# A delta-rule scan with its triangular inverses worked out on VectorE ahead of the chain

**Trace summary.** How to read it: one execution, slowest core, us unless ns; L and a number is a source line. 1 busy time by engine, 2 the same in 40 slices (tenths; PEclk the granted TensorE clock), 3 DMA queues, 4 the chain that set the end, 5 groups by cost and what they waited for, 6 DMA issues and landing times. The chain is left out here.

```text
span 1961.6 us, 23883 instructions
## 1 busy us (share of the span) xinstructions
PE 1739.0 (89%) x9058; PEld 1166.4 (59%) x9058; DVE 696.4 (36%) x1410; ACT 405.1 (21%) x865; POOL 213.1 (11%) x368
## 2 busy tenths in 40 slices
PE   6999997788877659999948999999859999999998
PEld 3556675445544436666638888888626666666443
DVE  4110012456554210234645566655664100010233
ACT  4000003455554111021232222222101000000101
POOL 0000001333323310000022111111000000000000
PEclk8999997799999779999969999999959999999999
DMA  9103301400000431110020000000011310000021
GB/s 401 60 1 122 114 5 46 152 12 1 2 1 30 137 99 39 43 43 22 0 35 4 1 0 0 0 0 1 3 38 68 145 51 32 32 32 1 22 86 48
DMA packets 55858, 94.60 MB, mean 48 GB/s; under 512 B 18220, under 2 KB 44245, under 8 KB 51358
## 3 DMA queue, kind: packets, MB, share of 16 engines
q1 hardware_dynamic: 52750, 83.87, 12.4%
q0 software_dynamic: 1824, 5.25, 0.8%
q10 hardware_dynamic: 1200, 4.33, 0.6%
HBM read 85.03 MB, written 12.55 MB: 50 GB/s over the span
## 5 line engine op out<-in xcount | busy, mean ns | idle before, releaser
L47 PE MATMUL ogP<-hT,ow 128*128 128x352 f32 x768 | 231.7, 462 | 10.2 <-DMA oo<-in_w_o 10.2
L47 PE MATMUL gfP<-hT,gw 128*128 128x352 f32 x768 | 230.1, 463 | 5.6 <-DMA gw<-in_w_feat 5.6
L47 PEld LDWEIGHTS ogP<-hT,ow 128*128 128x128 f32 x768 | 146.8, 191 | 93.7 <-DMA oo<-in_w_o 11.7
L47 PEld LDWEIGHTS gfP<-hT,gw 128*128 128x128 f32 x768 | 146.9, 192 | 87.5 <-DMA gw<-in_w_feat 5.8
L47 PE MATMUL frontP<-hT,w 128*128 128x352 f32 x384 | 113.9, 459 | 0.0
L1374 PE MATMUL psA<-x,lt 128*128 128x128 f32 (+1 forms) x784 | 100.0, 281 | 15.1 <-ACT xt L1487 13.3
L1374 PEld LDWEIGHTS psA<-x,lt 128*128 128x128 f32 (+1 forms) x784 | 91.1, 192 | 24.8 <-ACT xt L1487 20.9
L201 PE MATMUL tokP<-xc,hT 128*128 128x404 f32 (+1 forms) x288 | 100.3, 511 | 3.9 <-ACT hT L236 3.9
L47 PEld LDWEIGHTS frontP<-hT,w 128*128 128x128 f32 x384 | 72.9, 190 | 41.1 <-issue 0.7
L1561 DVE TENSOR_TENSOR yy<-psA,lvl 128x512 f32<-128x512 f32 (+1 forms) x98 | 66.3, 682 | 86.9 <-PE psA L1374 86.9
L795 PE MATMUL sP<-zbT,qT 64*128 64x512 f32 (+3 forms) x384 | 80.2, 525 | 14.3 <-DVE nm L902 10.3
(11 more groups left out here) (345 smaller groups left out, 2412.9 us busy)
## 6 DMA issues: line engine op xcount, KB each, us to landing
xc<-in_w_ada SPq DMA_DIRECT2D x4, 2048.0 KB, 19.8
xc<-in_cmp_pool SPq DMA_DIRECT2D x64, 128.0 KB, 2.0
gw<-in_w_feat SPq DMA_DIRECT2D x7, 1024.0 KB, 4.7
...
qkv<-in_x SPq DMA_DIRECT2D x8, 512.0 KB, 3.2
```

What stands on the lines that cost most here:

```text
L47: mm = pe.matmul(out[:, b, 0:TB], w[:, k, ft * P:(ft + 1) * P], x[:, k, b * TB:(b + 1) * TB], start=(k == 0), stop=(k == KT - 1))
```

**Starting point.**

| | us |
|---|---|
| median of 3 runs | 1962.95 (1962.41 to 1964.75) |
| the profiled execution | 1963.21 |
| its span, first to last instruction | 1961.6 |
| TensorE / weight loads / VectorE busy | 1739.0 / 1166.4 / 696.4 |
| ScalarE / GpSimd busy | 405.1 / 213.1 |
| mean granted TensorE clock | 0.941 |

**Reference program.**

```python
decay = exp(where(tri, gc_i - gc_j, -inf))                  # gc: running sum of g
kb = kc * beta
lmat = where(strict, (kb @ kc.T) * decay, 0)
tmat = triangular_solve(eye + lmat, eye)                     # the inverse
u, w = tmat @ (vc * beta), tmat @ (kb * exp(gc))
a_intra = where(tri, (qc @ kc.T) * decay, 0)
def step(s, xs):                                             # over the chunks, in order
    v_new = u_ - w_ @ s
    o = (q_ * exp(g_)) @ s + a_ @ v_new
    s = s * exp(g_last) + (k_ * exp(g_last - g_)).T @ v_new
```

**Modification.** All 8 prompt tiles are prepared first. `lt` now holds the negated lower products of all tiles, `at` goes to a scratch in DRAM and comes back tile by tile. Keys are multiplied by halves of 64 rows, so that `kz` with its zeros goes. Then VectorE gathers the 32x32 diagonal triangles of four tiles (32 matrices, four blocks each: 128 lanes) by 32x32 transposes, one triangle to a partition, and inverts them lane by lane: row by row up to 8x8, then by blocks of 8 and 16, each step a product into `tmp` and a reduction (`dots`). Seven transposes put the results back into `lt` and `x11`. It does so twice, for tiles 0 to 3 and 4 to 7 (`inverses`). TensorE joins the blocks to 64 and 128 with products of 32 and 64 columns (`level_*`), one tile ahead of the chain. The chain has four links, each a group on TensorE and a copy on ScalarE: `right_side` with r, `solve` with v_new, `state` with S, `outputs` with the output; decay of the state and the part of the output from the state are accumulated by products. The sample tile works the same way, with its triangle solved by three sweeps, and its state products use masked keys `kem` that sum over the sequences in PSUM; the scaling of its states is on POOL. The loads of `lvl` are gone.

The core of the diff (lines are shifted left; the old bodies, which the kernel above shows, and the sample part but for its sweeps are left out):

```diff
+for t in range(QT):
+    sp.wait_ge(prep_out, 4 * t + 4)
+    sp.dma_start(atD[t], atw[t % 2]).then_inc(st_a[t % 2], 16)
+for i in range(2):
+    sp.wait_ge(st_a[i], 16 * HB)
+for t in range(QT):
+    if t >= 2:
+        sp.wait_ge(chain_mm, 4 * (t - 2) + 4)
+    sp.dma_start(atr[t % 2][:].rearrange("p h t -> p (h t)"), atD[t]).then_inc(ld_a[t % 2], 16)
...
+for t in range(QT):
+    k, v = heads3(qkv[:, t, 1, :]), heads3(qkv[:, t, 2, :])
+    po.wait_ge(t_done, 4 * QT + t)
+    po.tensor_tensor(heads3(kb1), k, bc(negbeg[:, t, :], P), ALU.mult).then_inc(chain_scaled, 1)
+    po.tensor_tensor(v, v, bc(ab_t[:, t, H:2 * H], P), ALU.mult).then_inc(chain_scaled, 1)
+    po.tensor_tensor(k, k, bc(gex[:, t, 2, :], P), ALU.mult).then_inc(chain_scaled, 1)
+    if t:
+        po.wait_ge(chain_mm, 4 * (t - 1) + 2)
+    po.tensor_tensor(D, ident[:, :].unsqueeze(1).to_broadcast([P, NJ, P]),
+                     eglP[:, t, :].unsqueeze(2).to_broadcast([P, NJ, P]), ALU.mult).then_inc(chain_scaled, 1)
+    if t == HB:
+        po.wait_ge(chain_mm, 4 * HB)
         po.memset(SS[:], 0.0).then_inc(clear, 1)
+    if t == HB + 2:
+        po.wait_ge(sub_done, 2)
+        qs, ks, vs = (heads3(qkv[0:NS, QT, c, :]) for c in range(3))
+        po.tensor_tensor(heads3(kbs[0]), ks, bc(ab_t[0:NS, QT, H:2 * H], NS), ALU.mult).then_inc(smp_kb, 1)
+        po.tensor_tensor(heads3(kbs[1]), ks, bc(negbeg[0:NS, QT, :], NS), ALU.mult).then_inc(smp_kb, 1)
+        po.tensor_tensor(heads3(kbs[2]), qs, bc(gex[0:NS, QT, 0, :], NS), ALU.mult).then_inc(smp_kb, 1)
+        po.tensor_tensor(vs, vs, bc(ab_t[0:NS, QT, H:2 * H], NS), ALU.mult).then_inc(smp_kb, 1)
...
+def kk(t):
+    pe.wait_ge(t_out, 4 * t + 3)
     for a in range(2):
+        if t:
+            pe.wait_ge(prep_out, 4 * (t - 1) + 2 * a + 2)
+        for j in (2 * a, 2 * a + 1):
+            for h2 in range(2):
+                mm = pe.matmul(ps[:, 2 * h2 + a, j % 2 * 256:j % 2 * 256 + 256], kT[t % 2][pair_rows[h2], j, :], kq[t % 2][pair_rows[h2], j, :, :])
+        mm.then_inc(kk_done, 1)
+pe.wait_ge(g_read, 1)
+pe.wait_ge(exp_ready, 1)
+rows(0)
+for t in range(QT):
+    for n in range(4):
+        turn(t, n)
+    if t + 1 < QT:
+        rows(t + 1)
+    kk(t)
...
+def level_y32(t):
+    pe.wait_ge(sub_done, t // HB + 1)
+    if t == 0:
+        pe.wait_ge(t_out, 4 * QT)
+        pe.wait_ge(dec_part, 3 * QT)
+    else:
+        pe.wait_ge(lv_ev, 4 * t)
     for h in range(H):
+        for d in (0, 2):
+            mm = pe.matmul(ps[blk(d + 1), 5 + d // 2, h * B:(h + 1) * B], lt[blk(d), t, h, blk(d + 1)], x11[blk(d), t % HB * H + h, 0:B])
+    mm.then_inc(lv_mm, 1)
+def level_x32(t):
+    pe.wait_ge(lv_ev, 4 * t + 1)
+    for h in range(H):
+        pe.matmul(ps[blk(0), 7, h * B:(h + 1) * B], y32[blk(1), h, :], lt[blk(1), t, h, blk(1)])
+        pe.matmul(ps[blk(1), 7, h * B:(h + 1) * B], lt[blk(1), t, h, blk(1)], y32[blk(1), h, :])
+        mm = pe.matmul(ps[blk(2), 5, h * B:(h + 1) * B], y32[blk(3), h, :], lt[blk(3), t, h, blk(3)])
+    mm.then_inc(lv_mm, 1)
+def level_y64(t):
+    pe.wait_ge(lv_ev, 4 * t + 2)
+    for h in range(H):
+        mm = pe.matmul(ps[HD:P, 6, h * HD:(h + 1) * HD], lt[0:HD, t, h, HD:P], x11[0:HD, t % HB * H + h, :])
+    mm.then_inc(lv_mm, 1)
+def level_x64(t):
+    pe.wait_ge(lv_ev, 4 * t + 3)
+    for h in range(H):
+        mm = pe.matmul(ps[0:HD, 7, h * HD:(h + 1) * HD], y64[HD:P, h, :], lt[HD:P, t, h, HD:P])
+    mm.then_inc(lv_mm, 1)
+def right_side(t):
+    pe.wait_ge(chain_scaled, 4 * t + 2)
+    if t:
+        pe.wait_ge(chain_ev, 4 * (t - 1) + 1)
+    pe.matmul(R, ident[:], qkv[:, t, 2, :], start=True, stop=False, skip_group_check=True)
+    pe.wait_ge(t_out, 4 * QT + t + 1)
+    if t:
+        pe.wait_ge(chain_ev, 4 * (t - 1) + 3)
+    else:
+        pe.wait_ge(clear, 1)
+    for j in range(NJ):
+        mm = pe.matmul(R[:, j * P:(j + 1) * P], keT[t % 2][:, j, :], S[:, j, :], start=False, stop=True, skip_group_check=True)
     mm.then_inc(chain_mm, 1)
+def from_state(t):
+    if t:
+        pe.wait_ge(chain_ev, 4 * (t - 1) + 4)
+    for j in range(NJ):
+        pe.matmul(O[:, j * P:(j + 1) * P], qkv[:, t, 0, j * P:(j + 1) * P], S[:, j, :], start=(j == 0), stop=False, skip_group_check=True)
+    pe.wait_ge(chain_scaled, 4 * t + 4)
+    for j in range(NJ):
+        for h2 in range(2):
+            pe.matmul(SB[pair_rows[h2], j * HD:(j + 1) * HD], D[:, j, h2 * HD:(h2 + 1) * HD], S[:, j, h2 * HD:(h2 + 1) * HD],
+                      start=(j == 0), stop=False, skip_group_check=True)
+def solve(t):
+    pe.wait_ge(lv_ev, 4 * t + 4)
+    pe.wait_ge(chain_ev, 4 * t + 1)
     for h in range(H):
+        mm = pe.matmul(V[:, h * HD:(h + 1) * HD], lt[:, t, h, :], r[:, h * HD:(h + 1) * HD])
     mm.then_inc(chain_mm, 1)
+def state(t):
+    pe.wait_ge(chain_scaled, 4 * t + 3)
+    pe.wait_ge(chain_ev, 4 * t + 2)
+    for j in range(NJ):
+        for h2 in range(2):
+            h = 2 * j + h2
+            mm = pe.matmul(SB[pair_rows[h2], j * HD:(j + 1) * HD], qkv[:, t, 1, h * HD:(h + 1) * HD], vn[:, h * HD:(h + 1) * HD],
+                           start=False, stop=True, skip_group_check=True)
+    mm.then_inc(chain_mm, 1)
+def outputs(t):
+    pe.wait_ge(ld_a[t % 2], 16 * (t // 2 + 1))
+    for h in range(H):
+        mm = pe.matmul(O[:, h * HD:(h + 1) * HD], atr[t % 2][:, h, :], vn[:, h * HD:(h + 1) * HD], start=False, stop=True, skip_group_check=True)
+    mm.then_inc(chain_mm, 1)
+turn_ke(0)
+level_y32(0)
+level_x32(0)
+level_y64(0)
+level_x64(0)
+for t in range(QT):
+    more = t + 1 < QT
+    right_side(t)
+    from_state(t)
+    if more:
+        turn_ke(t + 1)
+        level_y32(t + 1)
+    solve(t)
+    if more:
+        level_x32(t + 1)
+    state(t)
+    if more:
+        level_y64(t + 1)
+    outputs(t)
+    if more:
+        level_x64(t + 1)
...
+def x32_out(t):
+    act.wait_ge(lv_mm, 4 * t + 2)
+    eight = lambda b, bank: ps[blk(b), bank, 0:H * B].rearrange("p (h c) -> p h c", h=H)
+    act.activation(x11[blk(1), t % HB * H:(t % HB + 1) * H, 0:B], eight(1, 7), ACT.Copy)
+    act.activation(lt[blk(0), t, :, blk(1)], eight(0, 7), ACT.Copy)
+    act.activation(lt[blk(2), t, :, blk(3)], eight(2, 5), ACT.Copy).then_inc(lv_ev, 1)
...
+def products(t):
+    dve.wait_ge(dec_ready, t + 1)
+    if t >= 2:
+        dve.wait_ge(st_a[t % 2], 16 * (t // 2))
     for a in range(2):
+        dve.wait_ge(kk_done, 2 * t + a + 1)
         for h2 in range(2):
+            p_ = ps[:, 2 * h2 + a, :].rearrange("p (j c t) -> p j c t", j=2, c=2)
+            hs = slice(4 * a + h2, 4 * a + 4, 2)
+            x = dve.scalar_tensor_tensor(lt[:, t, hs, :], p_[:, :, 0, :], -1.0, dec[t % 2][:, hs, :], ALU.mult, ALU.mult)
+        x.then_inc(prep_out, 1)
+        for h2 in range(2):
+            p_ = ps[:, 2 * h2 + a, :].rearrange("p (j c t) -> p j c t", j=2, c=2)
+            hs = slice(4 * a + h2, 4 * a + 4, 2)
+            x = dve.tensor_tensor(heads(atw[t % 2])[:, hs, :], p_[:, :, 1, :], dec[t % 2][:, hs, :], ALU.mult)
+        x.then_inc(prep_out, 1)
+decay(0)
+for t in range(QT):
+    if t + 1 < QT:
+        decay(t + 1)
+    products(t)
+linked = [0]
+def link(ins):
+    ins.then_inc(sub, 1)
+    linked[0] += 1
+def settle():
+    dve.wait_ge(sub, linked[0])
+def dots(dst, left, right, shape):
+    n = shape[0] * shape[1] * shape[2]
+    tmp = cut(T0, n).rearrange("p (a c k) -> p a c k", a=shape[0], c=shape[1])
+    settle()
+    link(dve.tensor_tensor(tmp, left.unsqueeze(2).to_broadcast([P, *shape]), right.rearrange("p k c -> p c k").unsqueeze(1).to_broadcast([P, *shape]), ALU.mult))
+    settle()
+    link(dve.tensor_reduce(dst, tmp, AX, ALU.add))
+def inverses(b):
+    tiles = slice(b * HB, (b + 1) * HB)
+    dve.wait_ge(prep_out, 4 * QT)
+    settle()
+    for d in range(4):
+        link(dve.transpose(Mg[blk(d)], lt[blk(d), tiles, :, blk(d)].rearrange("p a h t -> p t (a h)")))
+    if b == 0:
+        link(dve.memset(Xg, 0.0))
+        link(dve.memset(x11[0:B, :, B:2 * B], 0.0))
+        settle()
+        link(dve.memset(region[:, X0:X0 + 33 * B].rearrange("p (i x) -> p i x", i=B)[:, :, 0:1], 1.0))
+    step = lambda a, i: region[:, a + B * i:a + B * i + 4 * 264].rearrange("p (b x) -> p b x", b=4)
+    for i in range(1, 8):
+        tmp = cut(T0, 4 * i * i).rearrange("p (b c j) -> p b c j", b=4, c=i)
+        settle()
+        link(dve.tensor_tensor(tmp, step(M0, i)[:, :, 0:i].unsqueeze(2).to_broadcast([P, 4, i, i]),
+                               step(X0, 0)[:, :, 0:256].rearrange("p b (j w) -> p b w j", w=B)[:, :, 0:i, 0:i], ALU.mult))
+        settle()
+        link(dve.tensor_reduce(step(X0, i)[:, :, 0:i], tmp, AX, ALU.add))
+    for i in range(2):
+        dve.wait_ge(st_a[i], 16 * HB)
+    Y8 = [Yb[:, n * 64:(n + 1) * 64].rearrange("p (k c) -> p k c", k=8) for n in range(2)]
+    for n in range(2):
+        lo, hi = slice(16 * n, 16 * n + 8), slice(16 * n + 8, 16 * n + 16)
+        dots(Y8[n], Mg[:, hi, lo], Xg[:, lo, lo], (8, 8, 8))
+    for n in range(2):
```

(65 more changed lines are left out.)

565 lines of the change are left out of this document (220 added, 345 removed).

**After the run.** New time over old: 0.9165, so faster.

The changed kernel took 1799.8 us (median of 4 runs, 1796.5 to 1802.7) where the kernel before took 1962.7 (4 runs beside them): a ratio of 0.9165, 95% interval 0.915 to 0.9179. The profiled execution took 1802.7 us with a span of 1801.0. The prediction was 1804, range 1765 to 1900: the sign and the time were right, the range held. Term by term the sum was less right than its total: preparation, levels and chain were put too high, the inverses, the meeting of the halves and the effect of the clock too low.

What follows compares the result with a forecast made beforehand. TensorE was taken as the bound, through the inverse's six levels. Phases summed in time to a scan end of 1308 instead of 1466.7, 158.7 us gained: 1804.5, forecast 1804 us, range 1765 to 1900.

Steps and rivals of the forecast that it cites:

- What bounds the kernel: Scan-stage tiles before the change: TensorE bound, busy 43.45 of 46.18 us; the inverse's six levels 28 of the 43 us.
- Start and preparation: Scan start, then eight tiles prepared: exponentials at 1015.2, first tile 9.5 us at low clock, then 6.5 each, ending 1077.
- First half of the inverses: VectorE alone, TensorE waiting: 47 us, the middle between 41.3 and 54 at the strided pace, ending 1124.
- Levels of tile 0: After the first inverses: serial, TensorE at the low clock, 14 us in all, ending 1138.
- Chain tile: Each tile of the chain: 13.2 us of TensorE work at high clock, 15 us with waits and form changes, against 46.18.
- changes of form: TensorE in a chain tile: about ten changes between array forms, taken at 1.3 us.
- The open wait: In a chain tile, level_y64 waits for three copies of x32 behind state's products: 0.5 us open.
- The two halves meet: At tile 3: VectorE waits for its levels until 1185, its last transposes take 11 us, TensorE loses 7 us.
- The low clock in the chain: Rival: gaps and small products bring 1.2 GHz, 12 us a tile and 8 in the sample part, 1908 us; chance 0.15.
- small products don't pipeline: Rival: 144 level, D and state passes a tile each wait 0.192 us, adding 167 us, 1971 us; chance 0.07.
- Dominating inverses: Rival: VectorE's strided pace everywhere, transposes at 3.8 us, 75 us a half, 1848 us in all; chance 0.15.
- Sample part: End of the scan stage: 46 us, between 36 and 53, towards the slow clock; stage ends at 1308.

Runs made afterwards that it cites:

- m1_costs: Changed kernel with single VectorE and TensorE operations added behind the stage's last work; one profile: contiguous transposes some 1.24 us, strided 1.93; no kernel time given.
- c1_late_wait: Changed kernel with VectorE's wait for tile 3's level products moved from ahead of all seven last transposes to ahead of the last three: 1785.9 us, ratio 0.9093.
- c3_warm: Changed kernel with 50 unread 128x512 products of ident by ident on TensorE during the first half of the inverses, old wait kept: 1797.4 us, ratio 0.9159.
- c4_few_levels: Changed kernel with level products of one head instead of all eight in tiles 1 to 7: 1796.3 us, ratio 0.914.
- c5_levels_twice: Changed kernel with each level product issued twice: 1838.3 us, ratio 0.9354.

**Why the prediction was right.**

**What bounds the kernel** held: the six levels were the tile, as five of them show.

**Start and preparation** (forecast end 1077, measured 1069.8 with the stage begun 1.2 us later): 8 us too high. The clock was up from the first tile, where I had put 9.5 us, and a tile took 6.2 us for 6.5. The 256-column passes ran two strips beside each other, 16 in 2.00 us, as the earlier trace rows had said. VectorE was busy 5.2 us a tile and not the bound.

**First half of the inverses** (forecast 47, measured 55.07): 8 us too low, and the step that failed is the middle that I took between 41.3 and 54. The term with the error is the transposes: eleven at 1.27 were 14.0 us, they took 21.9. The multiplications took 5.4 us above the contiguous pace; the rest came out. All that had a step on one side went near the pace of the strided reduction of the earlier trace rows (1.89 for 1.23), and the three transposes with a step on both at 2.19. The multiplications step by 8, 16 or 32 elements. That row was the nearest, and the sum by it, 54, was right to 1 us; I had set it aside because its step was longer than most here. For eight of the eleven transposes that was a misreading of the change: they step through `lt` from head to head by 128 elements, the row's own step. The Trainium skill's "SBUF — State Buffer", Specifications (TRN2), cited against the change, would have given the same 54, and the runs agree with its direction: with a step of 16 elements, 1.88 us for 1.23.

**Levels of tile 0** (14, measured 8.8): the small passes overlapped more than the single strip of the earlier trace rows: at the low clock 32 of them took under 1.1 us. **Chain tile** (15, measured 12.62 at full clock): level products cost 3.6 us and not 4.65, D and state, at 0.85 each in the sum, 0.6 to 0.7, since their passes lie in two strips of columns. The term of 1.3 us for changes of form was mostly not there: read from start to start, changes included, the six groups of 128 rows took 7.3 us where the sum had 6.9, and nothing else is left in the 12.62 but the parts named here. The open wait was 0.42 for 0.5.

**The two halves meet**: mechanism and place were right, the size was 10.6 us for 7, since the chain was faster (lv_mm came at 1174 where I had 1185), and the transposes behind it slower (14.4 for 11). Moving the wait shows the mechanism: 7.8 us of it went.

**Rivals.** The low clock in the chain was partly true, and the sum left it out: tiles 0 and 4 to 6 took 1.5, 2.8, 1.4 and 3.4 us above 12.62, tile 3 about 5 beside its wait, 14 us against the 96 of the full rival; TensorE was busy all through three of these tiles, which my argument against the rival had ruled out. That small products don't pipeline fell: 48 passes cost 0.7 us over three strips, and twice the products 2.9 us a tile at full clock. The Trainium skill's "TensorEngine Tiling (Array Packing)", Key Properties, cited there, is borne out on both counts: strips worked in parallel, and a change of form cost some 0.11 us, an estimate from the pairs of m1_costs, where the estimate by it had taken 0.192. Dominating inverses was wrong in size, the transposes at 1.90 to 2.19 us and not 3.8.

**Sample part** (46, measured 44.5) held. **Sum**, measured less forecast: preparation -8.4, inverses +8.1, levels -5.2, the chain's tiles -18, the low clock in them +14, meeting +3.6, sample -1.5, ahead of the stage +1.2 and the output stage +4.5 make -1.7; the profiled execution came in 1.8 us under its sum of 1804.5. The time was right partly because the errors were of both signs; a range of 135 us allowed for any two of them.

Left open: why the granted clock fell within tiles in which TensorE waited no more than 0.42 us, at 1227 in the changed kernel, at 1186.8 and 1213 in two others, and nowhere in tiles 5 and 6 of c1_late_wait and c3_warm, which have the same waits. With the 0.42 us filled it didn't fall there either, but neither did it without, so no cure is shown. Idle time is not needed for a fall. Behind the scan stage of m1_costs TensorE didn't wait once after 1294.79; the clock was 1.00 from 1300.08 on and fell at 1310.08, 4 us into the alternation of small and large products, to 0.51. A pair of large passes, 0.43 us at 1307.39 above, shows it:

```profile
1294.79 5.37 PE L1539 MATMUL psA<-ident 128*128 128x512 f32 x6 [1.48 <-DVE lt L1799]
...
1310.08 0.67 PE L1552 MATMUL psA<-ident 128*128 128x64 f32 x2
```

With c4_few_levels and c5_levels_twice, which have fewer and more small products and lower clocks both, this says that idle time can't be the whole cause; what is the rest, no run here separates.
